# Third layer's first values into banks 6 and 7, two dense groups ahead of the transposes in sum steps, and the first two down blocks split over K

## The chip, the cores and the metric

One core of one Trainium2 chip runs the whole program. The metric is the device time of one execution in microseconds (us). Three runs of the kernel before took 2009.22, 2011.84 and 2011.59 us, median 2011.59.

## The reference

The input x has 512 tokens of 1024 features. Three layers act on it one after another:

- Layer A: norm, projection to q, k, v, output gate and two rows of gates per head, a gated recurrence in chunks of 64 over 8 heads, projection back, residual; then norm and a gated feed-forward (silu(h Wg) * (h Wu)) Wd with 2816 hidden features.
- Layer B: keys and values from one normed copy of h, queries from another, attention over 16 heads with relative bias and causal blocks, projection, residual, feed-forward as above, and a final norm.
- Layer C (`second_block`): norm, one projection to q, k, v of a branch a (4 heads, two softmax maps each, difference attention with a norm of each head's output) and q, k, v of a branch b (8 heads, neighbourhood attention on an 8 x 64 grid), two gates, merge, projection, normed residual, feed-forward with a normed residual.

All values are float32.

## The kernel before, in words

**Tiles and arithmetic.** Activations lie transposed: feature tiles of 128 partitions by 512 tokens. Every dense product is made of three TensorE matmuls (`three`, L1726 to L1728): activation and weight are each split into a high part (hidh, xh, wh) and a low part (hidl, xl, wl), and low times high, high times low and high times high are added in one PSUM bank of 512 columns.

**Weights.** A stage is a list of blocks. SyncE loads block b into `stage[par]` (par is b modulo 2), ScalarE copies it to `wh[par]` (L613, a CAST), VectorE subtracts to get `wl[par]` (L1094), and TensorE multiplies. There are two buffers each. The semaphore `w_lo` counts the prepared blocks, `mm_done` the multiplied ones, `block_out` the blocks whose PSUM banks have been read. ScalarE's copy for block b waits until `mm_done` has reached b - 1, which is that block b - 2, whose buffer it takes, has been multiplied. Block b uses banks 2*par and 2*par + 1, and TensorE waits before it until `block_out` has reached b - 1.

**Order on ScalarE and VectorE in a stage** (`linear`). Both engines work through a fixed list: prepare block b + 1, then the epilogue of block b. The epilogue of an up block makes one tile of hidden features: two scalings by VectorE (L1175, L1176), a sigmoid (L654), two products (L1178, L1180), the high copy (L656) and the low part (L1182). Between the last step of a stage and the first of the next, the list is: prepare block 0 of the next stage, epilogue of this stage's last block, then prepare block 1 of the next stage.

**Feed-forward.** The 2816 hidden features go in two halves of 12 and 10 tiles: up{f}0, down{f}0, up{f}1, down{f}1 for f = 0, 1, 2. A down stage has 8 blocks, each of 128 output features, in one PSUM bank. A block of down{f}0 takes 12 tiles of k (36 matmuls), one of down{f}1 takes 10 (30 matmuls). In `multiply`, the first block waits for each hidden tile at its own k. The epilogue of a down{f}0 block is one addition (L1195) or copy (L1193) on VectorE. The epilogue of a down{f}1 block is longer: VectorE adds into `res` (L1195), ScalarE then makes the high part for the next norm and one or two squares or copies (L618, L639 to L646), VectorE the low part and sums of squares (L1109, L1121, L1103, L1129). Before down{f}1 ScalarE loads an activation table (L889), which stands in its list after the last up tile's high copy and before the weights of block 1.

**Start of layer C** (`attention_c`). TensorE multiplies C_qa0 and C_ka0, then `turn_rs(2)` waits for `fin_step` 5 (VectorE's final scale in `rs`, L1563), turns the scale into rows by four small transposes into bank 6 (L2217), and then multiplies C_va0 (96 matmuls of 256 columns) into banks 0 and 1, for which it also waits for the epilogue of C_qa0. ScalarE's `rows_of_rs` (L970) copies the turned scale to `rst` and raises `rst_ready`, for which TensorE waits after C_va0 and VectorE before C_va0's epilogue (L1154). VectorE's list: weights of C_va0, the second reciprocal (L1561), L1563, epilogues of C_qa0 and C_ka0 (L1142), weights of the next block, an absolute distance (L1580), eight tiles of `final_residual` (L1568), the epilogue of C_va0, then the first scores.

**Steps of layer C.** 32 steps follow, 16 of branch a and 16 of branch b. In step s TensorE makes the scores (L1982), at times the product with the values (L1993, L2001), then a third of the step's dense units, the transposes of the probabilities of step s - 1 into bank 6 (L2019), and the other thirds. VectorE adds the bias and takes the row maximum (L1606), ScalarE the exponential (L990), VectorE the normalised probabilities (L1637 to L1649), ScalarE copies the transposes to `bpt` (L1010). A dense unit is three or six matmuls of 512 or 256 columns, and a step holds 6 or 7 units (C_RATE). In a step of branch b there are two sets of transposes, with a third of the units between them, since both go to bank 6 and the second waits for the copy of the first. In steps 6, 10, 14 and 18 (the sum steps, one for each head of branch a) TensorE also sums a head's squares with ones into bank 6 (L2007), ScalarE takes the logarithm from there (L996, `d_ln`), and the transposes wait for it.

Of the kernel before, what the change touches and what calls it, by code (L numbers as in the profile page):

```python
# [11 lines left out]
P = 128  # L12
# [3 lines left out]
TT = S // P  # L16
# [8 lines left out]
DA_HEADS = 4  # L25
# [145 lines left out]
def build(nc, x, a_w_in, a_b_gate, a_g_head, a_w_out, b_w_q, b_rel_bias, b_w_o, kv_norm_g, w_kv,  # L171
# [8 lines left out]
    with ExitStack() as ctx:  # L180
# [190 lines left out]
        def by_block(tile, turned=False):  # L371

            v = tile.rearrange("p (b r c) -> p b r c", r=NA_ROWS, b=NCB)
            return v[:, :, ::-1, ::-1] if turned else v

        HALF = [slice(0, S // 2), slice(S // 2, S)]
        cout, up20 = st["C_out"].b0, st["up20"].b0
        OUT_W = [(wh[:, 0], wl[:, 0]), (w1h, w1l), (wh[:, 1], wl[:, 1]), (w3h, w3l)]
# [228 lines left out]
        def _(act):  # L607
# [359 lines left out]

            def rows_of_rs(n):
                act.wait_ge(rst_t, n)
                nc.scalar.copy(rst[:, :, :], psum[:, 6, 0:TT * 8].rearrange("p (t h) -> p t h", t=TT)).then_inc(rst_ready, 1)  # L970

            def attention_c():
                first = st["C_qa0"].b0
# [114 lines left out]
        def _(dve):  # L1088
# [41 lines left out]

            def epilogue(name, b, i, par):
                s = st[name]
                ps = psum[:, 2 * par:2 * par + 2, :]
                both = rs[:, :].unsqueeze(1).to_broadcast([P, 2, S])
                dve.wait_ge(mm_done, b + 1)
                if name[:3] in ("A_q", "A_k"):
# [584 lines left out]
        def _(pe):  # L1721
# [31 lines left out]
                        return yh[:, 6:8], yl[:, 6:8]  # L1753
                return {"down": (hidh, hidl), "store": (mgh, mgl)}.get(st[name].kind, (xh, xl))

            def multiply(name, b, par, first):


                s = st[name]
                pe.wait_ge(w_lo, b + 1)  # L1760
                if not isinstance(b, int) or b >= 2:
                    pe.wait_ge(block_out, b - 1)
                if first:
                    sem_, count = ready(name)
                inh, inl = inputs(name)
                kt = s.kt
                whp, wlp = wh[:, par], wl[:, par]
                if s.kind in ("tokens", "gate"):
                    for t in range(TT):
                        o = psum[:, 2 * par + t // 2, 256 * (t % 2):256 * (t % 2) + 256]  # L1770
                        for k in range(kt):
                            if first and t == 0:
                                pe.wait_ge(sem_, count + k + 1)
                            last = three(o, inh[:, k, t * P:(t + 1) * P], inl[:, k, t * P:(t + 1) * P],
                                         whp[:, k * 256:(k + 1) * 256], wlp[:, k * 256:(k + 1) * 256],
                                         k == 0, k == kt - 1)
                elif s.kind == "down":
                    for k in range(kt):
                        if first:
                            pe.wait_ge(sem_, count + k + 1)  # L1780
                        last = three(psum[:, 2 * par, :], whp[:, k * P:(k + 1) * P], wlp[:, k * P:(k + 1) * P],
                                     inh[:, k, :], inl[:, k, :], k == 0, k == kt - 1)
                else:
                    order = [(a, k) for k in range(kt) for a in range(2)] if first else [
                        (a, k) for a in range(2) for k in range(kt)]
                    for a, k in order:
                        if first and a == 0:
                            pe.wait_ge(sem_, count + k + 1)
                        c = (a * DT + k) * P if s.kind == "up" else k * 256 + a * P
                        last = three(psum[:, 2 * par + a, :], whp[:, c:c + P], wlp[:, c:c + P],  # L1790
                                     inh[:, k, :], inl[:, k, :], k == 0, k == kt - 1)
                last.then_inc(mm_done, 1)
# [169 lines left out]
            def attention_c():  # L1962
                first = st["C_qa0"].b0
                multiply("C_qa0", first, 0, True)
                norm_total(4)
                multiply("C_ka0", first + 1, 1, False)
                turn_rs(2)
                multiply("C_va0", first + 2, 0, False)
                pe.wait_ge(rst_ready, 3)
                for s in range(C_STEPS + 2):  # L1970
                    n, qt = divmod(s, TT)
                    head = n - 1
                    if s < C_STEPS:
                        if qt == 0 and n % 2 == 0:
                            pe.wait_ge(block_out, st["C_k" + ("a0", "a1", "b0", "b1")[n // 2]].b0 + 1)
                        if s:
                            pe.wait_ge(s_biased, C_SCORE0 + 2 * s)
                        t = qk if s < DA_STEPS else qkb
                        k0, k1 = key_tiles(s)
                        for a in range(2):  # L1980
                            rows = slice(DH * a, DH * a + DH)
                            mm(psum[:, 4 + a, 0:width(s)], t[rows, n % 4, qt * P:(qt + 1) * P],  # L1982
                               t[rows, 4 + n % 4, k0 * P:k1 * P], start=True, stop=True).then_inc(s_done, 1)
                    if head >= 0 and qt == 1:
                        pe.wait_ge(t_out, c_turns(TT * n))
                        pe.wait_ge(y_lo, C_HEAD0 + head)
                        if head < DA_HEADS:
                            pe.wait_ge(block_out, st[f"C_va{head // 2}"].b0 + 1)
                        else:
                            pe.wait_ge(v_in, 512 * ((head - DA_HEADS) // 2 + 1))  # L1990
                        if head < DA_HEADS:
                            for k in range(TT):
                                last = mm(psum[:, 7, :], cva[:, k, head * P:(head + 1) * P], bpt[:, 0, k, :],  # L1993
                                          start=(k == 0), stop=(k == TT - 1))
                        else:
                            if head == DA_HEADS:
                                pe.wait_ge(pt_zero, 1)
                            for k, q0, q1 in ((1, 0, 4), (2, 1, 4), (0, 0, 2), (3, 2, 4)):
                                for a in range(2):
                                    c = (head - DA_HEADS) * P + DH * a  # L2000
                                    last = mm(psum[DH * a:DH * a + DH, 7, q0 * P:q1 * P], cvb[:, k, c:c + DH],  # L2001
                                              bpt[:, a, k, q0 * P:q1 * P], start=(k == 1), stop=(k == 3))
                        last.then_inc(pv_done, 1)
                    if 0 <= head < DA_HEADS and qt == 2:
                        pe.wait_ge(d_sq, head + 1)
                        pe.wait_ge(t_out, c_turns(s - 1))
                        mm(psum[:, 6, :], ones[:, :], ss[:, :], start=True, stop=True).then_inc(d_ss, 1)  # L2007
                    units_of(c_stream, s, 0, 3)
                    u = s - 1
                    for a in range(2):  # L2010
                        if 0 <= u < C_STEPS and (a == 0 or u >= DA_STEPS):
                            i = c_turns(u) + a
                            pe.wait_ge(s_prob, i + 1)
                            pe.wait_ge(t_out, i)
                            if a == 0 and 0 <= head < DA_HEADS and qt == 2:
                                pe.wait_ge(d_ln, head + 1)
                            row = work[:, (C_SCORE0 + 2 * u + a) % 4, :]
                            for k in range(width(u) // P):
                                last = nc.tensor.transpose(psum[:, 6, k * P:(k + 1) * P], row[:, k * P:(k + 1) * P],  # L2019
                                                           ident[:, :])  # L2020
                            last.then_inc(t_done, 1)
                        units_of(c_stream, s, a + 1, 3)
                merge(st["C_merge"].b0, 0, True)
                merge(st["C_merge"].b0 + 1, 1)
                with nc.tensor.Fori(1, st["C_merge"].blocks // 2) as j:
                    merge(st["C_merge"].b0 + 2 * j, 0)
                    merge(st["C_merge"].b0 + 2 * j + 1, 1)
# [16 lines left out]
            def out_and_up(name, up, norm):  # L2044
# [51 lines left out]
                with nc.tensor.Fori(1, u.blocks // 2) as j:  # L2096
                    multiply(up, u.b0 + 2 * j, 0, False)
                    multiply(up, u.b0 + 2 * j + 1, 1, False)

            def linear(name, norm=None):  # L2100

                s = st[name]
                multiply(name, s.b0, 0, True)
                if norm is not None:
                    norm_total(norm)
                multiply(name, s.b0 + 1, 1, False)
                if s.blocks == 4:
                    multiply(name, s.b0 + 2, 0, False)
                    multiply(name, s.b0 + 3, 1, False)
# [100 lines left out]
            def turn_rs(n):  # L2210
# [3 lines left out]
                else:  # L2214
                    pe.wait_ge(norm_rs, 2)
                for t in range(TT):
                    last = nc.tensor.transpose(psum[:, 6, t * 8:(t + 1) * 8], rs[0:8, t * P:(t + 1) * P], ident[0:8, 0:8])  # L2217
                last.then_inc(rst_t, 1)

            def tile_turn(k):  # L2220
# [62 lines left out]
```

## Time and profile before

| what | value |
|---|---|
| median of 3 runs | 2011.59 us |
| the profiled execution's own time | 2010.86 us |
| its span, first to last instruction | 2009.1 us |
| TensorE (PE) busy | 1976.2 us, 98% |
| VectorE (DVE) busy | 1039.6 us, 52% |
| ScalarE (ACT) busy | 713.0 us, 35% |
| mean granted TensorE clock | 0.996 |
| TensorE's share of the chain that ended last | 91% |

The span leaves out 1.76 us of the execution's own time, before its first and after its last instruction. Matmuls are pipelined: a matmul of 512 columns is shown with 0.39 us while the next one starts about 0.23 us after it, so the text counts from start to start. A number in square brackets at the end of a timeline row is the idle time of that engine just before the instruction, with the instruction that ended it.

### The profile page before, as it was taken

To read this page: it belongs to the slowest core of one execution; us is meant where nothing else is said; L and a number is where in the kernel's file an instruction comes from. 1 tells how busy PE (TensorE), PEld (TensorE's weight loads), DVE (VectorE), ACT (ScalarE), POOL (GpSimd) and SP (SyncE) were. 2 spreads that over 40 slices of the span, in tenths; PEclk is the share of its full clock that TensorE was granted. 3 is DMA by queue.
4 is the path that set the end of the run, shared out by engine and by line. 5 is a ranking of instruction groups with operands and counts; after the bars stand their busy time and mean duration, and the time that the engine had idled before them with its cause. 6 is when DMAs were issued, how large, how long until landed. Compare 5 with 4: busy or idle time off the path is not lost.

```text
span 2009.1 us, 25417 instructions
## 1 busy us (share of the span) xinstructions
PE 1976.2 (98%) x9918; PEld 1608.7 (80%) x9918; DVE 1039.6 (52%) x1458; ACT 713.0 (35%) x1058; POOL 18.8 (1%) x57
## 2 busy tenths in 40 slices
PE   8999999999999999999999999999999999999998
PEld 6988788888888777778888887767778998888887
DVE  5354565435465455475534556665445585533544
ACT  5342442212243444443212243444433452213232
POOL 0000000000000000000000000000000000000000
PEclk9999999999999999999999999999999999999999
DMA  4421423233233221233233324122323323233322
GB/s 151 97 63 50 116 66 104 87 111 96 81 89 125 101 83 53 78 91 99 84 105 104 87 81 138 57 64 59 102 76 96 114 64 104 76 106 91 104 67 81
DMA packets 299983, 180.79 MB, mean 90 GB/s; under 512 B 19179, under 2 KB 295764, under 8 KB 299900
## 3 DMA queue, kind: packets, MB, share of 16 engines
q1 hardware_dynamic: 288959, 178.90, 30.6%
q10 hardware_dynamic: 10941, 0.75, 0.4%
q8 instruction: 55, 0.90, 0.2%
q14 instruction: 28, 0.23, 0.0%
HBM read 175.80 MB, written 2.75 MB: 89 GB/s over the span
## 4 chain that ended last, share of the span: by engine, by line
PE 91%; DVE 4%; ACT 3%; issue 1%; DMA 1%; SPq 0%; DVEq 0%; ACTq 0%
PE psum L1726 28%; PE psum L1728 27%; PE psum L1727 27%; PE psum L1982 1%; PE psum L1935 1%; DVE wl L1094 1%; PE psum L1944 1%; PE psum L1907 1%; PE psum L1957 1%; PE psum L2019 1%; PE psum L1993 1%; ACT wh L613 1%; PE psum L1874 1%; DMA stage<-in_ffn_w_up_dram 1%; PE psum L2001 1%
## 5 line engine op out<-in xcount | busy, mean ns | idle before, releaser
L1094 DVE TENSOR_TENSOR wl<-stage,wh 128x2048 fp32r<-128x2048 f32 (+2 forms) x170 | 353.0, 2076 | 124.9 <-ACT wh L613 118.3
L613 ACT CAST wh<-stage 128x2048 fp32r<-128x2048 f32 (+2 forms) x164 | 283.3, 1727 | 229.5 <-PE psum L1728 221.4
L1726 PE MATMUL psum<-xl,wh 128*128 128x512 f32 (+1 forms) x768 | 305.7, 398 | 2.7 <-DVE work L1176 1.5
L1726 PE MATMUL psum<-x2l,wh 128*128 128x512 f32 x768 | 302.8, 394 | 1.6 <-DVE wl L1094 1.2
L1728 PE MATMUL psum<-x2h,wh 128*128 128x512 f32 x768 | 299.1, 389 | 0.0
L1727 PE MATMUL psum<-x2h,wl 128*128 128x512 f32 x768 | 299.0, 389 | 0.0
L1728 PE MATMUL psum<-xh,wh 128*128 128x512 f32 (+1 forms) x768 | 293.6, 382 | 0.0
L1727 PE MATMUL psum<-xh,wl 128*128 128x512 f32 (+1 forms) x768 | 293.0, 382 | 0.0
L1726 PE MATMUL psum<-hidl,wh 128*128 128x512 f32 x528 | 205.7, 390 | 2.6 <-DVE wl L1094 2.6
L1728 PE MATMUL psum<-hidh,wh 128*128 128x512 f32 x528 | 205.4, 389 | 0.0
L1727 PE MATMUL psum<-hidh,wl 128*128 128x512 f32 x528 | 205.4, 389 | 0.0
L1726 PEld LDWEIGHTS psum<-xl,wh 128*128 128x128 f32 x768 | 144.8, 189 | 47.7 <-issue 18.2
L654 ACT ACTIVATE work<-work 128x512 f32<-128x512 f32 x66 | 41.7, 632 | 394.5 <-DVE work L1175 394.5
L1726 PEld LDWEIGHTS psum<-x2l,wh 128*128 128x128 f32 x768 | 144.2, 188 | 34.6 <-issue 1.8
L1728 PEld LDWEIGHTS psum<-x2h,wh 128*128 128x128 f32 x768 | 144.1, 188 | 30.1
L1727 PEld LDWEIGHTS psum<-x2h,wl 128*128 128x128 f32 x768 | 144.2, 188 | 29.9 <-issue 0.7
L1728 PEld LDWEIGHTS psum<-xh,wh 128*128 128x128 f32 x768 | 144.7, 188 | 28.6
L1727 PEld LDWEIGHTS psum<-xh,wl 128*128 128x128 f32 x768 | 145.1, 189 | 26.1 <-issue 1.7
L1726 PE MATMUL psum<-wl,xh 128*128 128x256 f32 x512 | 151.8, 296 | 0.9 <-DVE qk L1142 0.9
L1175 DVE TENSOR_TENSOR work<-psum,rs 128x512 f32<-128x512 f32 x66 | 45.5, 690 | 201.9 <-PE psum L1728 201.9
L1727 PE MATMUL psum<-wh,xl 128*128 128x256 f32 x512 | 145.3, 284 | 0.0
L1728 PE MATMUL psum<-wh,xh 128*128 128x256 f32 x512 | 145.3, 284 | 0.0
(342 smaller groups left out, 2621.3 us busy)
## 6 DMA issues: line engine op xcount, KB each, us to landing
stage<-in_ffn_w_gate_dram SPq DMA_DIRECT2D x44, 512.0 KB, 4.0
stage<-in_ffn_w_up_dram SPq DMA_DIRECT2D x44, 512.0 KB, 5.3
stage<-in_w_in_dram SPq DMA_DIRECT2D x40, 512.0 KB, 4.1
stage<-in_ffn_w_down_dram SPq DMA_DIRECT2D x32, 384.0 KB, 3.9
stage<-in_a_w_in_dram SPq DMA_DIRECT2D x22, 512.0 KB, 4.7
stage<-in_w_gate_dram SPq DMA_DIRECT2D x22, 512.0 KB, 4.1
stage<-in_w_up_dram SPq DMA_DIRECT2D x22, 512.0 KB, 5.3
stage<-in_ffn_w_down_dram SPq DMA_DIRECT2D x32, 320.0 KB, 3.5
```

The source lines that it names most:

```text
L613: nc.scalar.copy(wh[:, par, 0:n], stage[:, par, 0:n]).then_inc(w_hi, 1)
L654: nc.scalar.activation(work[:, 1, :], work[:, 0, :], ACT.Sigmoid).then_inc(h_sig, 1)
L1094: vec.tensor_tensor(wl[:, par, 0:n], stage[:, par, 0:n], wh[:, par, 0:n].bitcast(F32), ALU.subtract).then_inc(w_lo, 1)
L1175: vec.tensor_tensor(work[:, 0, :], ps[:, 0, :], rs[:, :], ALU.mult).then_inc(h_in, 1)
L1726: mm(out, a_hi, b_lo, start=start, stop=False)
L1727: mm(out, a_lo, b_hi, start=False, stop=False)
L1728: return mm(out, a_hi, b_hi, start=False, stop=stop)
L1874: mm(psum[:, 4 + a, c:c + n], qk[rows, 4 + p, t * P:(t + 1) * P], qk[rows, p, t * P:S], start=True, stop=True).then_inc(a_s, 1)
L1907: last = mm(psum[:, 4 + 2 * a + i // 2, c:c + A_DV + 1], pt[:, a, t, (i - t) * P:(i - t + 1) * P], av[:, 2 * p + a, t, :], start=(t == 0), ...
L1935: mm(psum[:, 4 + a, 0:n], bq[rows, p % 4, qt * P:(qt + 1) * P], bk[rows, p, 0:n], start=True, stop=True).then_inc(s_done, 1)
L1944: last = mm(psum[DH * a:DH * a + DH, 7, k * P:S], bv[:, p - 1, k, DH * a:DH * a + DH], bpt[:, a, k, k * P:S], start=(k == 0), stop=(k == T ...
L1957: last = nc.tensor.transpose(psum[:, 6, k * P:(k + 1) * P], work[:, g % 4, k * P:(k + 1) * P], ident[:, :])
```

## The change

Three parts.

1. C_va0 goes to banks 6 and 7 and is multiplied right after C_ka0, without a wait on `block_out`; the scale's rows are turned behind it, into bank 4; TensorE's wait for `rst_ready` stays behind the turn. VectorE's epilogue and ScalarE's copy read the new banks.
2. In the sum steps the second third of the dense units is moved ahead of the transposes. In step 18, which has two sets of transposes, no units are left between them.
3. The first two blocks of each of the six down stages are multiplied as: block 0 without its last two k tiles, block 1 without its last two, the last two of block 0, the last two of block 1. `mm_done` is raised after each of the last two pieces.

```diff
+        TURN_BANK = {1: 6, 2: 4}
...
             def rows_of_rs(n):
                 act.wait_ge(rst_t, n)
-                nc.scalar.copy(rst[:, :, :], psum[:, 6, 0:TT * 8].rearrange("p (t h) -> p t h", t=TT)).then_inc(rst_ready, 1)
+                nc.scalar.copy(rst[:, :, :], psum[:, TURN_BANK[n], 0:TT * 8].rearrange("p (t h) -> p t h", t=TT)).then_inc(rst_ready, 1)
...
-                ps = psum[:, 2 * par:2 * par + 2, :]
+                bank = 6 if name == "C_va0" else 2 * par
+                ps = psum[:, bank:bank + 2, :]
...
-            def multiply(name, b, par, first):
+            def multiply(name, b, par, first, bank=None):
...
-                if not isinstance(b, int) or b >= 2:
-                    pe.wait_ge(block_out, b - 1)
+                if bank is None:
+                    bank = 2 * par
+                    if not isinstance(b, int) or b >= 2:
+                        pe.wait_ge(block_out, b - 1)
...
                 multiply("C_ka0", first + 1, 1, False)
+                multiply("C_va0", first + 2, 0, False, 6)
                 turn_rs(2)
-                multiply("C_va0", first + 2, 0, False)
                 pe.wait_ge(rst_ready, 3)
...
                     units_of(c_stream, s, 0, 3)
                     u = s - 1
+                    summing = 0 <= head < DA_HEADS and qt == 2
+                    if summing:
+                        units_of(c_stream, s, 1, 3)
                     for a in range(2):
...
-                        units_of(c_stream, s, a + 1, 3)
+                        if a or not summing:
+                            units_of(c_stream, s, a + 1, 3)
...
+            def first_downs(name):
+                s = st[name]
+                sem_, count = ready(name)
+                def part(par, ks):
+                    for k in ks:
+                        pe.wait_ge(sem_, count + k + 1)
+                        last = three(psum[:, 2 * par, :], wh[:, par, k * P:(k + 1) * P], wl[:, par, k * P:(k + 1) * P],
+                                     hidh[:, k, :], hidl[:, k, :], k == 0, k == s.kt - 1)
+                    return last
+                for par in range(2):
+                    pe.wait_ge(w_lo, s.b0 + par + 1)
+                    pe.wait_ge(block_out, s.b0 + par - 1)
+                    part(par, range(s.kt - 2))
+                for par in range(2):
+                    part(par, range(s.kt - 2, s.kt)).then_inc(mm_done, 1)
...
             def linear(name, norm=None):
                 s = st[name]
-                multiply(name, s.b0, 0, True)
-                if norm is not None:
-                    norm_total(norm)
-                multiply(name, s.b0 + 1, 1, False)
+                if s.kind == "down":
+                    first_downs(name)
+                else:
+                    multiply(name, s.b0, 0, True)
+                    if norm is not None:
+                        norm_total(norm)
+                    multiply(name, s.b0 + 1, 1, False)
```

## Rows read from the trace of the kernel before

**Rows 1.** The page's busy times, whole span.
```profile
PE 1976.2 (98%) x9918; PEld 1608.7 (80%) x9918; DVE 1039.6 (52%) x1458; ACT 713.0 (35%) x1058; POOL 18.8 (1%) x57
```
**Rows 2.** TensorE's waits, whole span: who, for whom, total us, times, longest.
```profile
PE psum L1726 <- DVE wl L1094: 3.7, 4, 1.2
PE psum L1726 <- DVE res L1353: 3.7, 2, 3.3
...
PE psum L2019 <- ACT ss L996: 1.9, 3, 0.7
```
**Rows 3.** Timeline of TensorE, start of layer C: start us, us, instruction.
```profile
1244.77 0.39 PE L1728 MATMUL psum<-xh,wh 128*128 128x512 f32 x1
1248.72 0.41 PE L2217 MATMUL psum<-ident,rs 8*128 8x8 f32 x4 [3.57 <-DVE rs L1563]
1250.07 0.55 PE L1726 MATMUL psum<-wl,xh 128*128 128x256 f32 x1 [0.94 <-DVE qk L1142]
...
1263.23 1.13 PE L1982 MATMUL psum<-qk 64*128 64x512 f32 x4
...
1271.15 0.60 PE L2019 MATMUL psum<-ident,work 128*128 128x128 f32 x4
```
**Rows 4.** Timeline of VectorE, the same stretch.
```profile
1242.38 2.29 DVE L1094 TENSOR_TENSOR wl<-stage,wh 128x2048 fp32r<-128x2048 f32 x1 [2.25 <-ACT wh L613]
...
1255.49 4.06 DVE L1568 SCALAR_TENSOR_TENSOR res<-res,gains,ss 128x512 f32<-128x512 f32 x6
1263.34 1.23 DVE L1154 TENSOR_TENSOR cva<-psum,rst 128x1024 f32<-128x1024 f32 x1 [3.79 <-PE psum L1728]
...
1268.77 0.75 DVE L1645 SCALAR_TENSOR_TENSOR work<-work,rowinv 128x512 f32<-128x512 f32 x1
```
**Rows 5.** Timeline, start of layer B: the same turn, its copy and a table load.
```profile
631.84 0.41 PE L2217 MATMUL psum<-ident,rs 8*128 8x8 f32 x4
...
632.29 0.18 ACT L970 COPY rst<-psum 128x32 f32<-128x32 f32 x1 [8.79 <-PE psum L2217]
632.49 1.28 ACT L841 ACT_TABLE_LOAD   x1
```
**Rows 6.** Timeline of ScalarE, step 18: the second copy of transposes.
```profile
1393.18 0.48 ACT L1010 COPY bpt<-psum 128x384 f32<-128x384 f32 x1 [1.24 <-PE psum L2019]
```
**Rows 7.** Timeline of TensorE and ScalarE, start of down00 (12 tiles of k).
```profile
379.15 0.39 PE L1726 MATMUL psum<-hidl,wh 128*128 128x512 f32 x1
...
387.09 0.39 PE L1728 MATMUL psum<-hidh,wh 128*128 128x512 f32 x1
...
387.57 1.48 ACT L613 CAST wh<-stage 128x1536 fp32r<-128x1536 f32 x1 [3.37 <-PE psum L1728]
```
**Rows 8.** Timeline of VectorE, the same stretch.
```profile
384.23 1.76 DVE L1094 TENSOR_TENSOR wl<-stage,wh 128x1536 fp32r<-128x1536 f32 x1 [0.68 <-ACT wh L613]
...
389.08 1.76 DVE L1094 TENSOR_TENSOR wl<-stage,wh 128x1536 fp32r<-128x1536 f32 x1 [0.88 <-ACT wh L613]
```
**Rows 9.** Timeline of TensorE, start of down01 (10 tiles of k).
```profile
553.23 0.39 PE L1726 MATMUL psum<-hidl,wh 128*128 128x512 f32 x1
...
561.05 0.50 PE L1726 MATMUL psum<-hidl,wh 128*128 128x512 f32 x1 [0.86 <-DVE wl L1094]
```
**Rows 10.** Timeline of VectorE, the same stretch.
```profile
560.91 0.68 DVE L1195 TENSOR_TENSOR res<-res,psum 128x512 f32<-128x512 f32 x1
...
564.67 1.49 DVE L1094 TENSOR_TENSOR wl<-stage,wh 128x1280 fp32r<-128x1280 f32 x1 [0.28 <-ACT wh L613]
```
**Rows 11.** Windows of TensorE: stretch, length, busy (matmuls), granted clock, DMA share, GB/s.
```profile
239.60:243.20 3.60, 2.96 (x7) 0.53 0.82 232
243.20:246.80 3.60, 3.60 (x17) 1.00 0.26 64
1249.90:1253.50 3.60, 3.43 (x16) 0.53 0.34 113
```
**Rows 12.** Timeline of TensorE, the last wait of the program.
```profile
1997.15 1.52 PE L2250 MATMUL psum<-ones,ss 128*128 128x8 f32 x8 [2.17 <-DVE ss L1103]
```

More of the change, by code:

```diff
@@ L1769, in multiply @@
                     for t in range(TT):
-                        o = psum[:, 2 * par + t // 2, 256 * (t % 2):256 * (t % 2) + 256]
+                        o = psum[:, bank + t // 2, 256 * (t % 2):256 * (t % 2) + 256]
                         for k in range(kt):
@@ L2014, in attention_c @@
                             pe.wait_ge(t_out, i)
-                            if a == 0 and 0 <= head < DA_HEADS and qt == 2:
+                            if a == 0 and summing:
                                 pe.wait_ge(d_ln, head + 1)
@@ L2216, in turn_rs @@
                 for t in range(TT):
-                    last = nc.tensor.transpose(psum[:, 6, t * 8:(t + 1) * 8], rs[0:8, t * P:(t + 1) * P], ident[0:8, 0:8])
+                    last = nc.tensor.transpose(psum[:, TURN_BANK[n], t * 8:(t + 1) * 8], rs[0:8, t * P:(t + 1) * P], ident[0:8, 0:8])
                 last.then_inc(rst_t, 1)
```

## The prediction, written before the changed kernel was run

> **What bounds the kernel now.** I read the busy times first: TensorE works for 98% of the span and the next engine for 52% [rows 1]. So a change gains only where it takes out time in which TensorE stands still, and whatever makes it stand still counts in full. TensorE's list of waits [rows 2] says how little there is to take: the largest sums are 3.7 us. The reader should see there that three of the four waits for weights are about the same stall: they are the first moments of block 1 in down01, down11 and down21, one of which is in [rows 9]. The rest I took from timelines, engine by engine, at the three places that the diff touches.
>
> Two measures serve throughout. Dense matmuls of 512 columns start every 0.227 us: from 379.15 to 387.09 there are 35 steps [rows 7]. A wait costs a little more than its gap, since the pipeline refills: around 561.05 the gap is 0.86, and the matmul before it (29 steps after 553.23, at 559.81) lies 1.24 us back, 1.02 more than a normal step [rows 9]; the next step is 0.11 longer too.
>
> **Part 1, C_va0 ahead of the turn: -5.4 us.** Before, C_ka0's last matmul starts at 1244.77, the turn waits 3.57 us for the scale, and C_va0 waits a further 0.94 for C_qa0's epilogue and starts at 1250.07 [rows 3]. With banks of its own it needs only its weights, and these are ready at 1242.38 + 2.29 = 1244.67 [rows 4]: just in time for 1245.00. It then took 13.16 us to the first scores at 1263.23, but it began at the lower clock: the stretch 1249.90 to 1253.50 was granted 0.53, which is (1 - 0.53) x 3.6 = 1.7 us lost, of which I count 1.6 since C_va0 started 0.17 into it [rows 11]. Without the idle time ahead I expect no such drop, so C_va0 ends at 1245.00 + 13.16 - 1.6 = 1256.56. Now comes what the change adds: a turn and a copy on the path. In layer B the copy begins 0.45 after the turn and takes 0.18 [rows 5], plus 0.06 to wake TensorE: scores at 1257.25. ScalarE's list behind that copy is a table load of 1.28 [rows 5] and the next weights' copy, 1.48 x 2048 / 1536 = 1.97 [rows 7]: done by 1260.4. I cost their move at nothing, since VectorE is in C_va0's epilogue until 1260.7 (below) and has two biases to do before it wants them; without that cover they would cost up to 3.3. No DMA changes place, and the load of these weights is released by the low part at 1244.67, long before.
>
> What is late next is VectorE. Its final residual ends at 1255.49 + 4.06 = 1259.55, and its list from C_va0's epilogue to the first probabilities took 1263.34 to 1269.52, 6.18 us [rows 4]. Started at 1259.47 it ends at 1265.65, and the transposes can start at 1265.7. TensorE would be there at 1257.25 + (1271.15 - 1263.23) = 1265.17 [rows 3]. So it waits about 0.5, and the transposes start at 1265.7 instead of 1271.15: -5.4. Bounds: -3.0 if the lower clock comes anyway (1.6) and the waits are 0.8 longer, -6.4 if the last two waits vanish.
>
> **Part 2, sum steps: -1.8 us.** Three of the four sum steps wait for the logarithm, 1.9 us in gaps [rows 2], and with 0.15 each for the refill that is 2.3. The dense third that goes ahead lasts 1.4 us (6 matmuls of 512 columns, or 12 of 256), twice the longest gap of 0.7, so all of it goes. The transposes end later than before, but the last third (1.4 us) and the next scores still lie between them and the next bias, which waits for them. Step 18 loses its cover: the second set must wait for the copy of the first with nothing between. The copy begins about 0.45 after the transposes by [rows 5] and takes 0.48 [rows 6]: about 0.8 more than back to back. That step has its own small wait for the same probabilities, some 0.3, which goes. Sum -2.3 + 0.5 = -1.8; bounds -2.8 and -0.8.
>
> **Part 3, the K split: +22.9 us at full clock.** The split hides the wait for the last hidden tile. In the list of waits there is none for hidl [rows 2]: the first block's earlier k tiles (6 us and more) already cover it. So it gains nothing. It costs twice.
>
> First, block 1 starts six matmuls (1.36 us) earlier, and its weights are not there. In down00 they are ready at 384.23 + 1.76 = 385.99 [rows 8]; block 1 now wants them at 379.15 + 30 x 0.227 = 385.96: about 0.1 lost. In down01 they come at 561.0, as late as they are now, and the wait there grows from 0.86 to about 2.2.
>
> Second, and larger: block 0 is done only just before block 1. The weights of block 2 take block 0's buffer, so ScalarE may not begin them before `mm_done` counts block 0, and from there only six matmuls are left. The two-buffer scheme has lost its cover.
>
> Down with 12 tiles: block 0's last matmul started 0.48 before ScalarE's copy (387.09, 387.57) and the low part ended at 389.08 + 1.76 = 390.84, 3.75 us after it [rows 7, 8]. Now block 0's last matmul comes after 30 + 30 + 5 steps and the 0.1: 14.85 us after the stage's start. Block 2 starts at 14.85 + 3.75 + 0.06 = 18.66, before it was 72 x 0.227 = 16.34. +2.3, three times: +6.9.
>
> Down with 10 tiles: here ScalarE has block 0's whole epilogue ahead of block 2's weights in its list. From VectorE's addition to the end of the low part it took 560.91 to 564.67 + 1.49 = 566.16, 5.25 us, plus 0.45 from the last matmul to that addition [rows 10]. Block 1 again starts at 561.05; block 0's last matmul is 24 + 5 steps and the slow first one later, at 567.74, and block 2 starts at 567.74 + 5.70 + 0.06 = 573.50. Before: 561.05 + 0.11 + 30 x 0.227 = 567.97. +5.5 for down01 and down11; down21's epilogue has an instruction less on each engine, estimate +5.0. Together +16.0, which contains the larger wait before block 1. Block 3 and later: their chain is 5.7 against 6.8 us per block, so the stages are not slowed further. Bounds of this part: +16 (if each chain is a third shorter than what I add up) and +26.
>
> **The clock: +4.4 us.** Both waits of 3.3 us or more in this trace (3.57 in [rows 3], 3.3 in [rows 2]) were followed by a stretch at the lower of the two levels, 1.2 instead of 2.4 GHz: granted 0.53 on average over 3.6 us, 7 matmuls started where the next equal stretch had 17 [rows 11]. Part 3 makes three idle times of 573.50 - (567.74 + 6 x 0.227 + 0.39) = 4.0 us (the third 3.5), so I add one low stretch each, at 1.5 (a part of it can fall into the idle time): +4.4. It also makes six idle times of 2.1 to 2.3 us. A wait of 2.17 was followed by the lower clock once [rows 12], but at the program's end, with hardly a matmul behind it; I count nothing for them.
>
> The Trainium skill, TensorE: Matmul & The Clock Gate, section Why this matters for your kernels, warns against idle gaps between bursts of matmuls, since TensorE then falls back to the lower clock. The trace agrees for the two waits above. Read broadly the rule speaks against all nine new idle times, which is a rival below; read not at all, the sum would lose the 4.4.
>
> **Sum.** -5.4 - 1.8 + 22.9 + 4.4 = +20.1. The profiled execution took 2010.86 us, 0.7 under the median of the runs: 2010.86 + 20.1 = 2031.0.
>
> **Rivals.**
> - *No low clock in the down stages.* For: most of TensorE's span is dense, the drops so far followed only two waits. Against: those two were shorter than the new ones. Time 2026.6, 14%.
> - *Low clock after all nine idle times.* 6 x 1.5 more, 2040. For: the one case of 2.17 us. Against: that case is unlike these. 12%.
> - *Part 1 does not do what it says.* C_va0's weights come only 0.3 us ahead; if something holds them, or the turn's path is longer, its gain shrinks towards nothing: 2036.4. Against: nothing else is new on VectorE up to there. 6%.
> - *Faster, the other side.* Block 2's weights are ready in time after all, so the split costs nothing and parts 1 and 2 stay: 2010.86 - 7.2 = 2003.7. It decides at one number: the chain from block 0's last matmul to the low part must be under the six matmuls of block 1, 1.4 us. The rows have 3.75 and 5.7. It would take a copy that does not wait for block 0, and the code has none. 4%.
>
> **How the numbers follow.** The forecast has 64%. The range takes in the clockless rival and most of the bounds, 2025 to 2038, and leaves out the faster case, most of the all-clock case and a tail. A measurement of this kernel tells apart about 0.2%, 4 us. Faster by more has 4% (the last rival), within it 1% (a half-failed one of those), slower 95%.
>
> **What the changed profile would show.** Part 1: C_va0 follows C_ka0 without a gap, the turn and a gap of about 0.6 behind it, granted clock 1.00 there. Part 2: no wait for L996; one of 0.8 for L1010 in step 18. Part 3: TensorE waits for wl (L1094) three times about 2 us and three times about 4 us in down{f}1, three times about 2 us in down{f}0, and the granted clock dips behind the long ones. I am wrong if block 2 of the down stages starts without a wait.

## The result, and the profile after

The changed kernel takes 2037.43 us (median of four runs, 2034.46 to 2039.32) beside 2011.40 for the kernel before: a ratio of 1.0133, 95% interval 1.0120 to 1.0145 (the ratios here and below are the recorded ones; the quotient of the two medians differs by up to 0.0005). It is slower by 26 us where I forecast 20. Scaled to the 2011.59 us of the first three runs the ratio gives 2038.3, just past the upper end of my range (2038); the median itself lies just inside it. The sign and the mechanism of the waits held; one term, the clock's, was far too small.

The busy times on the page of the profile answer to [rows 1]. TensorE has the same 9918 matmuls, is busy 10.5 us longer, and the span, 2037.6 us, is 28.5 us longer. So some 18 us are new idle time, and some 10 us are matmuls that took longer.

```profile
PE 1986.7 (98%) x9918; PEld 1613.5 (79%) x9918; DVE 1039.1 (51%) x1458; ACT 712.9 (35%) x1058; POOL 18.8 (1%) x57
```

TensorE's waits answer to [rows 2] (who, for whom, total us, times, longest). The three dense lines are now L1728 to L1730, `wl` is L1095, and the transposes of layer C are L2026.

```profile
PE psum L1728 <- DVE wl L1095: 26.5, 11, 4.1
PE psum L1728 <- DVE res L1355: 3.7, 2, 3.3
...
PE psum L2026 <- ACT bpt L1011: 0.7, 1, 0.7
```

Waits for the low part of the weights went from 3.7 us in four to 26.5 in eleven. The three waits for the logarithm are gone, and one for a copy of transposes has come.

**Start of down00**, to be read beside [rows 7, 8]; first TensorE's timeline, then VectorE's. Block 0's last matmul (392.60) and block 1's (393.96) are now six apart, and block 2 cannot begin before 396.48: the low part of its weights, started at 394.59, was not ready.

```profile
377.63 0.39 PE L1728 MATMUL psum<-hidl,wh 128*128 128x512 f32 x1
...
392.60 0.39 PE L1730 MATMUL psum<-hidh,wh 128*128 128x512 f32 x1
...
393.96 0.39 PE L1730 MATMUL psum<-hidh,wh 128*128 128x512 f32 x1
396.48 0.49 PE L1728 MATMUL psum<-hidl,wh 128*128 128x512 f32 x1 [2.14 <-DVE wl L1095]
...
447.16 0.39 PE L1728 MATMUL psum<-x2l,wh 128*128 128x512 f32 x1
```
```profile
394.59 1.76 DVE L1095 TENSOR_TENSOR wl<-stage,wh 128x1536 fp32r<-128x1536 f32 x1 [0.88 <-ACT wh L614]
```

The stage, first matmul to the next stage's first, lasts 447.16 - 377.63 = 69.53 us; it was 65.28.

**Start of down01**, beside [rows 9, 10], again TensorE and then VectorE. Two waits: 2.21 before block 1, and 4.06 before block 2, behind block 0's whole epilogue (572.53 to the low part's end at 577.78).

```profile
563.78 0.50 PE L1728 MATMUL psum<-hidl,wh 128*128 128x512 f32 x1 [2.21 <-DVE wl L1095]
...
572.10 0.39 PE L1730 MATMUL psum<-hidh,wh 128*128 128x512 f32 x1
...
573.46 0.39 PE L1730 MATMUL psum<-hidh,wh 128*128 128x512 f32 x1
577.92 0.49 PE L1728 MATMUL psum<-hidl,wh 128*128 128x512 f32 x1 [4.06 <-DVE wl L1095]
```
```profile
572.53 0.69 DVE L1197 TENSOR_TENSOR res<-res,psum 128x512 f32<-128x512 f32 x1 [8.81 <-PE psum L1730]
...
576.29 1.49 DVE L1095 TENSOR_TENSOR wl<-stage,wh 128x1280 fp32r<-128x1280 f32 x1 [0.26 <-ACT wh L614]
```

**The clock**, beside [rows 11]: windows of TensorE (stretch, length, busy and matmuls, granted clock, DMA share, GB/s) behind three of the new waits, the short one of down00 and both of down01. Each is at the lower level, with 9 or 10 matmuls in 3.4 us. The fourth row is behind the first wait of down21 (2.21 us, ended at 1968.79), where the clock stayed full. The last row is the stretch behind the long wait in layer A (3.3 us, [rows 2]) that before was granted 0.53: here the wait is the same and the clock stayed full too. I call a stretch at the lower level a low stretch.

```profile
397.90:401.30 3.40, 3.40 (x9) 0.51 1.03 290
565.20:568.60 3.40, 3.40 (x10) 0.50 0.64 185
578.85:582.25 3.40, 3.40 (x10) 0.50 0.69 193
...
1968.80:1973.60 4.80, 4.80 (x21) 1.00 0.47 137
...
239.60:243.20 3.60, 3.60 (x17) 1.00 0.99 271
```

In all, eight of the nine new waits were followed by a low stretch, all but that first one of down21.

**Start of layer C**, beside [rows 3, 4]: TensorE, then VectorE. C_va0 follows C_ka0 (1269.55, 1269.78) without a gap, the turn comes at 1281.38 and costs one wait of 0.27, and the first transposes wait 0.34 for the probabilities, which VectorE ends at 1290.43 at the end of an unbroken list.

```profile
1269.55 0.39 PE L1730 MATMUL psum<-xh,wh 128*128 128x512 f32 x1
1269.78 0.28 PE L1728 MATMUL psum<-wl,xh 128*128 128x256 f32 x1
...
1281.38 0.41 PE L2247 MATMUL psum<-ident,rs 8*128 8x8 f32 x4
1282.06 1.13 PE L1986 MATMUL psum<-qk 64*128 64x512 f32 x4 [0.27 <-ACT rst L971]
...
1290.49 0.66 PE L2026 MATMUL psum<-ident,work 128*128 128x128 f32 x4 [0.34 <-DVE work L1647]
```
```profile
1278.98 5.38 DVE L1570 SCALAR_TENSOR_TENSOR res<-res,gains,ss 128x512 f32<-128x512 f32 x8
1284.28 1.22 DVE L1156 TENSOR_TENSOR cva<-psum,rst 128x1024 f32<-128x1024 f32 x1
...
1289.68 0.75 DVE L1647 SCALAR_TENSOR_TENSOR work<-work,rowinv 128x512 f32<-128x512 f32 x1
```

**Step 18**, TensorE's timeline: the second transposes wait for the copy of the first.

```profile
1408.87 0.49 PE L2026 MATMUL psum<-ident,work 128*128 128x128 f32 x3
1410.02 0.52 PE L2026 MATMUL psum<-ident,work 128*128 128x128 f32 x3 [0.66 <-ACT bpt L1011]
```

**The account by stretch.** Differences from the profile of before, in us, each from a stretch's first matmul to the next one's (the row of the start begins at the program's first matmul, that of the end closes at its last); every column is a profiled execution of its own.

| stretch | predicted | after | e1 | e2 | e3 | e4 | e8 |
|---|---|---|---|---|---|---|---|
| down00 | +2.3 | +4.25 | 0.00 | +2.66 | +2.68 | +0.27 | +2.65 |
| down10 | +2.3 | +4.25 | 0.00 | +2.64 | +2.71 | +0.22 | +2.65 |
| down20 | +2.3 | +4.30 | 0.00 | +4.27 | +2.68 | +0.25 | +2.67 |
| down01 | +7.0 | +8.95 | -0.01 | +8.80 | +5.71 | +3.24 | +9.79 |
| down11 | +7.0 | +8.92 | -0.01 | +8.94 | +5.71 | +1.63 | +8.64 |
| down21 | +6.4 | +6.72 | -0.01 | +6.70 | +5.12 | +1.39 | +9.43 |
| C, to the first scores | -6.0 | -5.98 | -5.97 | +0.36 | -5.97 | -5.97 | -5.93 |
| on to the first transposes | +0.5 | +0.50 | +0.46 | 0.00 | +0.48 | +0.46 | +0.51 |
| on to the last transposes | -1.8 | -1.94 | -1.99 | 0.00 | -1.98 | -1.99 | -1.96 |
| start, up to down00 | 0 | -1.67 | -1.75 | -0.70 | +0.46 | +0.43 | -1.73 |
| end, behind down21 | 0 | 0.00 | -1.67 | -0.01 | -1.66 | -3.32 | -1.66 |

The predicted column has the 4.4 us of the clock shared out over the 10-tile stages. The six down stages add 37.4 us in the profile after, where I had 27.3. The last two rows are no effect of the change. No changed code runs before down00. Behind down21 stands the wait of 2.17 [rows 12], and the row follows the clock there: 0 where two windows of 3.4 us behind that wait are at the lower level, as before, -1.67 where one is and -3.32 where none is.

### The profile page after: what moved, and what is told of

It is laid out like the page before. It is cut to its first block, busy times and chain, and to the rows that moved or that the text cites. A ratio compares the mean times of both kernels' runs of the same rounds, so it can differ in the third digit from the quotient of the medians.

```text
span 2037.6 us, 25416 instructions
## 1 busy us (share of the span) xinstructions
PE 1986.7 (98%) x9918; PEld 1613.5 (79%) x9918; DVE 1039.1 (51%) x1458; ACT 712.9 (35%) x1058; POOL 18.8 (1%) x57
## 4 chain that ended last, share of the span: by engine, by line
PE 90%; DVE 5%; ACT 3%; issue 1%; DMA 1%; SPq 0%; DVEq 0%; ACTq 0%
PE psum L1728 27%; PE psum L1730 27%; PE psum L1729 27%; DVE wl L1095 2%; PE psum L1986 1%; PE psum L1939 1%; ACT wh L614 1%; PE psum L1948 1%; PE psum L1911 1%; PE psum L1961 1%; PE psum L2026 1%; PE psum L1997 1%; PE psum L1878 1%; DMA stage<-in_ffn_w_up_dram 1%; PE psum L2005 0%
## 5 line engine op out<-in xcount | busy, mean ns | idle before, releaser
L1095 DVE TENSOR_TENSOR wl<-stage,wh 128x2048 fp32r<-128x2048 f32 (+2 forms) x170 | 353.0, 2077 | 122.3 <-ACT wh L614 115.7
L1728 PE MATMUL psum<-xl,wh 128*128 128x512 f32 (+1 forms) x768 | 305.4, 398 | 3.2 <-DVE wl L1671 1.6
L1728 PE MATMUL psum<-x2l,wh 128*128 128x512 f32 x768 | 302.8, 394 | 2.3 <-DVE wl L1095 1.8
L1730 PE MATMUL psum<-x2h,wh 128*128 128x512 f32 x768 | 299.1, 389 | 0.0
L1730 PE MATMUL psum<-xh,wh 128*128 128x512 f32 (+1 forms) x768 | 293.6, 382 | 0.0
L1728 PE MATMUL psum<-hidl,wh 128*128 128x512 f32 x528 | 212.1, 402 | 24.6 <-DVE wl L1095 24.6
L1729 PE MATMUL psum<-hidh,wl 128*128 128x512 f32 x528 | 210.6, 399 | 0.0
L1730 PE MATMUL psum<-hidh,wh 128*128 128x512 f32 x528 | 210.4, 398 | 0.0
L1728 PEld LDWEIGHTS psum<-xl,wh 128*128 128x128 f32 x768 | 144.7, 188 | 47.7 <-issue 18.2
L1728 PEld LDWEIGHTS psum<-x2l,wh 128*128 128x128 f32 x768 | 144.2, 188 | 35.5 <-DVE wl L1095 2.7
L1730 PEld LDWEIGHTS psum<-x2h,wh 128*128 128x128 f32 x768 | 144.2, 188 | 30.3
L1730 PEld LDWEIGHTS psum<-xh,wh 128*128 128x128 f32 x768 | 144.7, 188 | 28.8
L1728 PE MATMUL psum<-wl,xh 128*128 128x256 f32 x512 | 151.0, 295 | 0.0
L1730 PE MATMUL psum<-wh,xh 128*128 128x256 f32 x512 | 144.7, 283 | 0.0
```

What stands on the lines that cost most here:

```text
L1095: vec.tensor_tensor(wl[:, par, 0:n], stage[:, par, 0:n], wh[:, par, 0:n].bitcast(F32), ALU.subtract).then_inc(w_lo, 1)
L1728: mm(out, a_hi, b_lo, start=start, stop=False)
L1729: mm(out, a_lo, b_hi, start=False, stop=False)
L1730: return mm(out, a_hi, b_hi, start=False, stop=stop)
```

## The experiments

All were timed beside the kernel before on the same chip; its median there was 2010.20 us for e1 to e4, 2010.42 for e5 to e8 and 2009.76 for e9.

**e1_parts12: undo the split.**

```diff
-                if s.kind == "down":
-                    first_downs(name)
-                else:
-                    multiply(name, s.b0, 0, True)
...
+                multiply(name, s.b0, 0, True)
```

> Parts 1 and 2 without the K split. My theory (all of the loss is the split): -5.5 at the start of layer C and -1.9 in the steps, so 7.4 us under the kernel before, about 2003.5 us, and the down stages as before (65.3 and 55.7 us from first matmul to the next stage's). Rival (the three parts are tangled, the split's delays are what lets parts 1 and 2 gain): less than 4 us gained.

Measured: 2000.31 us, ratio 0.9953 (0.9940 to 0.9967), 9.9 us faster than before and 3.2 below what I expected. The down stages are those of before to 0.01 us, and layer C has gained the same 5.5 and 2.0. The profile has 3.4 us more than these in the first and last rows of the table, which tell nothing of the change. Of the first row's 1.75, 1.4 are gained before the long wait in layer A, most of it in the first 16 us. The low stretch behind that wait did not come either, but gave only 0.3, since TensorE then waited for weights that it had found ready before:

```profile
245.09 0.50 PE L1728 MATMUL psum<-x2l,wh 128*128 128x512 f32 x1 [0.72 <-DVE wl L1095]
```

So all of the loss is the split's, and without it the change is a gain.

**e2_split_only: the split on the kernel before.**

```diff
+                if s.kind == "down":
+                    first_downs(name)
+                else:
+                    multiply(name, s.b0, 0, True)
```

> The K split alone on the kernel before. My theory: the six down stages take 28 to 38 us more (22.9 us of waits and one to nine stretches at the lower clock of 1.6 us each), so 2039 to 2049 us, seven above the kernel after. Rival (the parts interact): the same time as the kernel after or less.

Measured: 2045.11 us, ratio 1.0179 (1.0163 to 1.0194). The down stages add 34.0 us, layer C 0.4. The parts add up within the noise (34.9 for this run and -9.9 for e1 make 25.0, beside 26 to 27 for the kernel after): neither helps the other. Two of the three 12-tile stages are 1.6 us shorter here than in the profile after. The windows show why: behind the wait of down00 the clock stayed full, while behind the first wait of down01 it fell.

```profile
399.00:402.40 3.40, 3.40 (x17) 1.00 1.05 292
563.60:567.00 3.40, 3.40 (x9) 0.50 0.65 193
```

**e3_filler: fill the waits with matmuls whose results nobody reads.**

```diff
+                def fill(n):
+                    for i in range(n):
+                        mm(psum[:, 7, :], hidh[:, 0, 0:P], hidh[:, 0, :], start=True, stop=True)
                 for par in range(2):
+                    if par and s.kt == 10:
+                        fill(9)
                     pe.wait_ge(w_lo, s.b0 + par + 1)
...
+                fill(9 if s.kt == 12 else 15 if name == "down21" else 18)
```

> The kernel after with matmuls into an unused bank in the nine idle times (9, 18 or 15 of them by its length), so that TensorE works on while it waits; block starts are not to be delayed. If the lower clock there comes of the idle time, the down stages lose their low stretches (eight in the profile of after, 1.6 us each) and keep their waits: 12 to 13 us less, about 2025 us. If the low stretches have another cause, or the matmuls of the down stages are slow because two banks' sums are interleaved, the time stays at 2035 to 2039.

Measured: 2026.02 us, ratio 1.0079 (1.0064 to 1.0095). With 105 matmuls more it is faster than the kernel after. TensorE's timeline in down00 shows the nine fillers where the wait was, and the window behind them has the full clock (the stretch of after at this place had 9 matmuls and 0.51).

```profile
395.99 2.20 PE L2122 MATMUL psum<-hidh 128*128 128x512 f32 x9
398.29 0.49 PE L1728 MATMUL psum<-hidl,wh 128*128 128x512 f32 x1
```
```profile
398.30:401.70 3.40, 3.40 (x15) 1.00 0.67 194
```

The mean granted clock is 0.998 against 0.990. The 12-tile stages are 2.7 us longer than before, as are the two of e2 that stayed at full clock (2.66 and 2.64), so the fillers delayed nothing. That the time fell speaks against the rival in which the interleaved sums make the matmuls slow. The stages at full clock cost 3 x 2.7 + 2 x 5.7 + 5.1 = 24.6 us, where I had added up 22.9. The rest of the 37.4, 12.8 us, is the lower clock: 1.6 us for each of eight low stretches.

**e4_early0: finish block 0 first.**

```diff
                 for par in range(2):
...
-                    part(par, range(s.kt - 2))
-                for par in range(2):
-                    part(par, range(s.kt - 2, s.kt)).then_inc(mm_done, 1)
+                    part(par, range(2 if par else s.kt - 2))
+                part(0, range(s.kt - 2, s.kt)).then_inc(mm_done, 1)
+                part(1, range(2, s.kt)).then_inc(mm_done, 1)
```

> The kernel after with another order of the pieces: block 0 without its last two k tiles, two k tiles of block 1, the last two of block 0, the rest of block 1. It still splits both blocks over K, but block 0 is done 24 or 30 matmuls ahead of block 1. My theory (block 2's weights wait for block 0, and only what is left of block 1 covers them): the waits before block 2 go to under 0.3 us each, the ones before block 1 in the 10-tile stages stay at 2.2: 4.5 us over e1_parts12 plus up to three low stretches of 1.6, 2008 to 2013 us. Rival (splitting over K costs by itself, whatever the order): above 2025.

Measured: 2008.39 us, ratio 0.9991 (0.9982 to 1.0000). Both blocks are still split over K, yet the 12-tile stages cost 0.2 instead of 4.3 us. In the 10-tile stages the one wait left is that before block 1, and only the one of down01 was followed by a low stretch (down01, TensorE's timeline):

```profile
561.99 0.50 PE L1728 MATMUL psum<-hidl,wh 128*128 128x512 f32 x1 [2.21 <-DVE wl L1095]
```

So in the 12-tile stages it is the order that costs, not splitting. In the 10-tile stages the earlier start of block 1 still costs 1.4 to 1.6 us, and 3.2 with the low stretch. Even in the better order a split gains nothing: the stages are never shorter than before.

**e5_part1 and e6_part2: one part alone.** The first has the diff's edits to `multiply`, the epilogue, `turn_rs` and the order of C_va0; the second only those about `summing`.

> Part 1 alone on the kernel before. My theory: scores of layer C's first step 5.97 us earlier, the first transposes 5.5 us earlier, nothing else: about 2004.7 us beside a kernel before of 2010.2; a low stretch more or less elsewhere moves it by 1.6. Rival (part 1 gains only together with part 2): under 3 us.

> Part 2 alone. My theory: 2.0 us less from the first transposes of layer C to the last ones, of which the three waits for L996 give 2.4 and step 18 takes 0.4 back with a wait for the copy of its first transposes; about 2008.2 us. Rival: no gain, since the later transposes push back the copies and the probabilities.

Measured: part 1 2002.80 us, ratio 0.9965 (0.9952 to 0.9979); 5.97 us earlier scores, 0.47 given back at the transposes; the time is 1.9 below what I expected, and the profile has 3.1 less in the table's first and last rows. Part 2 2008.21 us, ratio 0.9989 (0.9980 to 0.9998); 2.07 us less up to the last transposes, with the wait of 0.7 in step 18. Each gains by itself, in its profile, what the sum had for it, and e5's profile still has the three waits for the logarithm. That e6's median fell on the expected 2008.2 is luck: its eleven times fall into two groups, 2004.1 to 2005.8 us with a mean granted clock of 0.997 or 0.998, and 2008.2 to 2010.9 with 0.994. The gain of part 2 rests on the trace.

**e8_hold4: hold four k tiles back instead of two.**

```diff
-                    part(par, range(s.kt - 2))
+                    part(par, range(s.kt - 4))
...
-                    part(par, range(s.kt - 2, s.kt)).then_inc(mm_done, 1)
+                    part(par, range(s.kt - 4, s.kt)).then_inc(mm_done, 1)
```

> The kernel after with four k tiles of each block held back instead of two. Block 1 then starts six matmuls earlier and has twice as many left after block 0. My theory: block 0's end is fixed by when block 1's weights come, not by how much is held back, so block 2 starts as late as before: the waits before block 2 shrink by 1.36 us each (to 0.8, 2.7 and 2.1) and the ones before block 1 grow by as much (1.4 and 3.6); the sum of both and the stages' lengths at full clock stay as in e3_filler. What can change is the clock: 0 to 9 low stretches, 2026 to 2038 us. Rival (the cover behind block 0 alone decides): six times 1.36 us less at full clock, under 2020 us without low stretches.

Measured: 2036.48 us, ratio 1.0132 (1.0116 to 1.0147), the kernel after's. TensorE's timeline, down00 and down01:

```profile
384.58 0.50 PE L1728 MATMUL psum<-hidl,wh 128*128 128x512 f32 x1 [1.29 <-DVE wl L1095]
396.54 0.49 PE L1728 MATMUL psum<-hidl,wh 128*128 128x512 f32 x1 [0.78 <-DVE wl L1095]
...
562.23 0.79 PE L1728 MATMUL psum<-hidl,wh 128*128 128x512 f32 x1 [3.57 <-DVE wl L1095]
577.22 0.49 PE L1728 MATMUL psum<-hidl,wh 128*128 128x512 f32 x1 [2.71 <-DVE wl L1095]
```

Twice the cover behind block 0, and the 12-tile stages are as long as e3's to 0.06 us: what the wait before block 2 loses, the one before block 1 takes. The length is set by two arrivals, block 1's weights and then block 2's, and each matmul that is moved ahead of one is missing behind it. The 10-tile stages came out at 8.6 to 9.8, again with low stretches, five in all. Three of these last 5 to 6 us behind their wait instead of 3.4, as in down01, and so the five cost 11.2 us over e3's stages and not 8:

```profile
562.30:567.40 5.10, 5.10 (x12) 0.50 0.45 129
```

**e7_table and e9_best: can both kernels be beaten?** In e1 one wait before block 1 of each down{f}1 was left. The edits, the first for e7, both for e9:

```diff
-                nc.scalar.preload_act_table(ACT.Sqrt)
-                linear(f"down{f}1")
+                linear(f"down{f}1", lambda: nc.scalar.preload_act_table(ACT.Sqrt))
```
```diff
-                    summing = 0 <= head < DA_HEADS and qt == 2
+                    summing = 0 <= head < DA_HEADS and qt == 2 and s <= DA_STEPS
```

> e1_parts12 with ScalarE's table load before the down{f}1 stages moved behind the weights of block 1 in ScalarE's list. In e1_parts12 block 1 of these stages waits 0.86 us each, and the chain of waits has the load of 1.28 in it. If the load is what makes it wait, each stage is 1.1 us shorter, since 1.28 is more than the wait: 2000.3 - 3.3 = 1997.0. Rival (the load lies beside a wait that would be there anyway, or it now delays the first squares and so block 2's weights): same time.

> e7_table with step 18 in the old order (a third of the units between its two sets of transposes), the other three sum steps in the new one. In the runs with part 2 step 18 waits 0.66 us for the copy of its first transposes. Theory: that wait goes and its old one (0.2) comes back, 0.4 us less than e7_table from the first to the last transposes (-2.4 against before instead of -2.0), about 1998.5 us: below what the times can tell, so the trace decides. Rival: the same or more time in these steps, since the old order's wait for probabilities grows when the steps before are shorter.

Measured: e7 1998.93 us, ratio 0.9944 (0.9931 to 0.9958). The trace decides: each down{f}1 is 1.15 to 1.16 us shorter. ScalarE's timeline in down01 has the load behind the copy, in time that was idle before, ahead of the first epilogue at 559.19; VectorE then has block 1's weights at 557.82, before TensorE's 558.27.

```profile
555.03 1.27 ACT L614 CAST wh<-stage 128x1280 fp32r<-128x1280 f32 x1
556.32 1.28 ACT L890 ACT_TABLE_LOAD   x1
559.19 0.72 ACT L619 ACTIVATE xh<-res,gains 128x512 fp32r<-128x512 f32 x1 [1.59 <-DVE res L1196]
```
```profile
556.33 1.49 DVE L1094 TENSOR_TENSOR wl<-stage,wh 128x1280 fp32r<-128x1280 f32 x1 [0.48 <-ACT wh L614]
```

The median is 1.4 us under e1's where 3.3 was expected; the two profiled executions are 3.1 apart (1997.44 and 2000.50). Why the medians differ by less is not shown: every run of both kernels lists a clock of 0.998 or 0.999, and the two were timed on different chips. e9 took 1996.95 us, ratio 0.9940 (0.9926 to 0.9954), the fastest of all, 12.8 us under the kernel before; its steps of layer C are 2.37 us shorter than before's instead of e7's 1.94, which is the 0.4 of the expectation. Times can't tell e9 from e7.

## Why the prediction came out as it did

- **Part 1** was right in its sum. Scores 5.98 us earlier (predicted 5.98), 0.50 given back because VectorE's list is next (0.5). From the turn's start to the scores it took 0.68 (0.69 in the sum); the idle time in it is 0.27 and not the 0.6 that I named for the profile, since the turn itself is busy for 0.41. The clock stayed full behind it.
- **Part 2** was right: -1.94 for -1.8, and step 18's new wait came where it was put, 0.66 in the gap.
- **Part 3, the waits.** Right in mechanism and nearly in size. The chains from block 0's last matmul to the low part are 396.35 - 392.60 = 3.75 and 577.78 - 572.10 = 5.68, as summed (3.75 and 5.70). I had block 2 of down00 at 18.66 us after the stage's start; it is 396.48 - 377.63 = 18.85. Down01: 20.3 predicted, 577.92 - 555.96 = 21.96 measured, of which 1.6 is the low stretch within. At full clock (e3) the six stages cost 24.6 for 22.9. I left out that a matmul or two around each wait also come late, about 0.1 each (396.48 to 396.81 is 0.33 and not 0.227).
- **The clock is the step that failed.** I added three low stretches, one for each wait of 3.5 to 4 us, and put the six waits of 2.1 to 2.3 at nothing. In the profile after five of those six were followed by one as well. Eight stretches at 1.6 (not 1.5) are 12.8 us and not 4.4: 8.4 us, all of what the down stages missed but the 1.7 above. The evidence was in the trace of before, the wait of 2.17 [rows 12] with this window of TensorE behind it, and I set it aside because of where it stood:

```profile
1997.60:2001.00 3.40, 3.40 (x18) 0.50 0.00 0
```

The rival with all nine at 2040 us was much nearer than its 12%. That the low stretches come of the idle time is shown by e3: with the idle time filled they are gone. This bears out the warning against idle gaps between bursts of matmuls that the Trainium skill gives in TensorE: Matmul & The Clock Gate, section Why this matters for your kernels. Which of the short waits are followed by one the runs leave open (five of six, three of six in e2, one of three in e4).
- **Luck.** The profiled execution is 28.5 us longer than that of before, 8.4 above the forecast. The down stages missed by 10.1, and the start of the program, which the change does not touch, gave back 1.7 by chance.
- **The range** followed from that step: it cut off most of the all-clock case.
- **The faster rival** needed the weights of block 2 within 1.4 us of block 0's end. The measured chains are the 3.75 and 5.68 us above.

## What to carry to other kernels

Before hiding a wait, find it in the list of waits: the one that the split was to hide was not there. With two weight buffers, finishing two blocks together frees both at once and leaves the next one's preparation bare; what counts is how much work stands between the first buffer's release and the need for it. Price each new wait on TensorE of two microseconds or more with a low stretch behind it, 1.6 us here, and not only with its own length: 10 of the 16 waits of 2.1 to 2.2 us in the down stages of after, e2, e4 and e8 had one.

## What the runs showed of the hardware

- Filling idle time with useless matmuls made the kernel 11 us faster (2026.02 against 2037.43), since a low stretch costs 1.6 us of dense work.
- The lower clock does not follow from a wait's length alone. Of the waits of 2.1 to 2.2 us in the down stages, five of six had a low stretch behind them in the profile after, three of six in e2, which has the same waits, one of three in e4, and the one in e8. Of those of 2.7 to 4.1 us, all had one in after and e2 (six) and four of five in e8; the exception is one of 3.57. None of the waits of 0.8 and 1.3 in e8 had one.
- The same wait had both outcomes from one profile to the next. The wait of 3.1 to 3.4 us in layer A was followed by a low stretch in the profiles of before, e2, e3, e4, e6, e8 and e9, and by none in those of after, e1, e5 and e7. The wait of 2.17 near the end of the program was followed by one in eight of the eleven profiles, not in e4, e6 and e9; here is the window behind it in e4's, with 33 matmuls where before had 18 (small ones, in the same code):

```profile
1997.60:2001.00 3.40, 3.40 (x33) 1.00 0.00 0
```

- Which waits are followed by one is not known ahead, and it makes runs of the same kernel differ: the kernel after's four lie 4.9 us apart, e1's five 1.0. The granted clock that each run lists goes with its time in after (2034.5 us at 0.993, 2039.3 at 0.990) and in e6's two groups, but not in e3's four. That this spread is the clock's alone is argued and not shown, as only one run of each kernel has a profile.
